# A two-layer hybrid decoder step on 8 cores: the second MLP fed with centred values scaled by the gain, its root applied where the sums leave PSUM, with other banks, buffers and end order

## The diff under test

The LayerNorm ahead of the second MLP is no longer applied to the values that enter it. ScalarE copies each centred chunk, times the gain, into the high part of XQB; VectorE makes the low part. The root, which is one number for each token, is multiplied in after the up product, by VectorE on HS. The LayerNorm's bias goes through the same product as one more column (NTB is NT1 + 2, one bias column and one of zeros), and enters as the bias of a Relu on ScalarE; Square and the high copy follow on ScalarE. The first two up units are computed chunk by chunk side by side as the copies arrive, the third one is split in halves, with the variance between them; the squares are added on VectorE, so that the variance is one product. The residual of this LayerNorm is made later (blocks 2 and 3) and added to the sums in block 4. `later_tiles` gets another split, a different one for ScalarE.

At the end, the down products of block 6 are no longer done behind block 7's up products; `tail` of blocks 6 and 7 comes first, then `head` of both for each half.

Banks are counted one further for all units but `kv` and `q` (the units `v1`, `gw` and `o1` keep theirs). In layer 1's attention three buffers (PT1, PT2, PT3) take turns for the turned probabilities, the fourth value turn goes to banks 6 and 7, and `pooled_out` comes ahead of `d_norm` on VectorE. In layer 0's last MLP block the high and low parts of T_OIN and T_OIN+1 come ahead of and between the root's steps. The offsets of some buffers move by up to 192 bytes.

```diff
-def later_tiles(b):
+def later_tiles(b, rounded=False):
...
+    if rounded:
+        return [[], both[3:5], both[5:6], both[6:8]] if b == 0 else [both[2 * j:2 * j + 2] for j in range(4)] if b < N_HB - 1 \
+            else [both[j:j + 1] for j in range(4)]
+    if b == 0:
+        return [both[0:2], both[2:3], both[3:5], both[5:6]]
+    if b == 1:
+        both = list(range(down_tile(0) + 2, down_tile(0) + 4)) + both
+        return [both[0:3], both[3:5], both[5:8], both[8:]]
...
     if key[0] in ("h", "gc", "gb"):
-        return 6 + u % 2
+        return 6 + (u + 1) % 2
...
-    return 5 + u % 3
+    return 5 + (u + (key[0] not in ("kv", "q"))) % 3
...
                 hidden(b_, g, (0, 1))
+                for t in tiles[0:1]:
+                    w_high(t)
                 ln_root(n)
-                hidden(b_, g, (2, 3))
+                hidden(b_, g, (2,))
+                for t in tiles[1:2]:
+                    w_high(t)
+                hidden(b_, g, (3,))
...
-                                    ((), (), (), (T_OIN,), (T_OIN + 1,), (), (), ()))
+                                    ((T_OIN,), (T_OIN + 1,), (), (), (), (), (), ()))
...
-                    if n and n not in SECOND_D:
-
-                        act.wait_ge(od_mm, VALUES.index(n - 1) + 1)
-                    act.activation((PT2 if n in SECOND_D else PT1)[:, :, :], turned[:, 0:N_BLK, :], ACT.Copy).then_inc(ptd_evac, 1)
+                    if n == 2:
+                        act.wait_ge(po_lo, 1)
+                    if n >= 3:
+
+                        act.wait_ge(od_mm, min(VALUES.index(m) for m in VALUES if m not in ("s1", "s2") and m >= n - 3) + 1)
+                    act.activation(turned_probs(n)[:, :, :], turned[:, 0:N_BLK, :], ACT.Copy).then_inc(ptd_evac, 1)
...
-            for t in range(T_O1 + 5, T_M1 + 8):
+            for t in range(T_O1 + 5, T_M1 + 5):
                 w_high(t)
...
+            for k in range(KC):
+                act.wait_ge(ln_cent, 8 * 4 + k + 1)
+                act.activation(XQB[:, k, 0:NT1], ZQ[:, k, :], ACT.Copy, scale=col(C_G + 8 * norm_of(4) + k)).then_inc(ln_hi, 1)
+                if k:
+                    square(k - 1)
+            square(KC - 1)
...
+            low_sums(0)
+            low_sums(1)
+            w_high(T_M1 + 5)
             ln_root(4)
-            w_high(T_M1 + 9)
-            ln_affine(4, range(KC))
...
+                    link(act.activation(HR[:, n % 2, :], HS[:, n % 2, 0:NT1], ACT.Relu, bias=HS[:, n % 2, NT1:NT1 + 1]))
+                    link(act.activation(HR[:, n % 2, :], HR[:, n % 2, :], ACT.Square))
                     if b_ >= 2:
                         act.wait_ge(down_mm, 4 * (b_ - 2) + j + 1)
                     act.activation(HIDQ[:, b_ % 2, j, 0:NT1], HR[:, n % 2, :], ACT.Copy).then_inc(hidq_hi, 1)
...
             for i in range(N_SLOTS):
+                if i - 1 in GW_AT:
+                    pooled_out(GW_AT[i - 1])
                 if 1 <= i <= len(JOBS_D):
                     d_norm(JOBS_D[i - 1])
-                if i - 1 in GW_AT:
-                    pooled_out(GW_AT[i - 1])
...
+            for k in range(KC + 1):
+                if k < KC:
+                    dve.tensor_tensor(ZQ[:, k, :], ZQ[:, k, :], PS[:, 4, 0:NT1], ALU.subtract).then_inc(ln_cent, 1)
+                if k >= 1:
+                    low_unscaled(k - 1)
             w_low(T_M1 + 2)
+            for k in range(1, KC):
+                add_square(k)
...
+            sums(0)
             w_low(T_M1 + 3)
             ln_root(4)
-            ln_scale(4, range(KC))
...
-                    dve.scalar_tensor_tensor(out=HR[:, n % 2, :], in0=HS[:, n % 2, :], scalar=0.0, in1=HS[:, n % 2, :],
-                                             op0=ALU.max, op1=ALU.mult).then_inc(hr_ready, 1)
+                    dve.tensor_tensor(HS[:, n % 2, :], HS[:, n % 2, :], LRS[1][:, :], ALU.mult).then_inc(hs_ready, 1)
...
             def v1_turn(j):
+                turned = TURN_V if j == 3 else TURN_B
                 result_taken(pe, ("v1", j, 1))
-                if j:
-
-                    pe.wait_ge(v_evac, j)
-                pe.wait_ge(ptd_evac, turns_before_v1(j))
+                if j == 3:
+
+                    result_taken(pe, ("gw", 3))
+                else:
+                    if j:
+
+                        pe.wait_ge(v_evac, j)
+                    pe.wait_ge(ptd_evac, turns_before_v1(j))
...
-                        pe.wait_ge(v_evac, v1_turns_before(n))
+                        pe.wait_ge(v_evac, min(v1_turns_before(n), 3))
...
+                    for k in range(KC):
+                        for j in range(2):
+                            packed(("up1", 0, j), chunks(up_tile(0) + j), XQB, {k: (ln_lo, 8 * 4 + k + 1)}, (k,), NTB)
+                    ready(up_tile(0) + 2)
+                    for part in (range(4), range(4, KC)):
+                        packed(("up1", 0, 2), chunks(up_tile(0) + 2), XQB, None, part, NTB)
+                        if 0 in part:
+                            variance(4)
...
-                if b_ == 1:
+                if b_ == 4:
                     residual()
...
+            for b_ in (N_HB - 2, N_HB - 1):
+                for k in range(4):
+                    ready(down_tile(b_) + k)
+                    pe.wait_ge(hidq_lo, 4 * b_ + k + 1)
+                    for h in range(2):
+                        last = tail(b_, k, h)
             last.then_inc(tail_mm, 1)
             for h in range(2):
+                for b_ in (N_HB - 2, N_HB - 1):
+                    for k in range(4):
+                        last = head(b_, k, h)
```

More of the change, by code:

```diff
@@ L75 @@
 NTAIL = NT1 - P
+NTB = NT1 + 2
 HW, LOW = 192, 256
@@ L421, in build, with turned_probs @@
         TURN_B = TURN.rearrange("p (b f) -> p b f", f=P)
+        TURN_V = PSF[:, 6 * 512:8 * 512].rearrange("p (b f) -> p b f", f=P)
+        def turned_probs(n):
+            return (PT1, PT2, PT3)[n % 3]
         def single_scores(second):
@@ L1080, in _, with square @@
                 act.activation(YQS[:, k:k + 2, 0:NT1], YQ[:, k:k + 2, :], ACT.Copy).then_inc(yq_hi, 1)
-            for t in range(T_O1 + 5, T_M1 + 8):
+            c0 = C_B + 8 * norm_of(4)
+            act.activation(XQB[:, :, NT1:NT1 + 1], COLS[:, c0:c0 + KC].rearrange("p (k a) -> p k a", a=1), ACT.Copy)\
+               .then_inc(bias_hi, 1)
+            for t in range(T_O1 + 5, T_M1 + 5):
                 w_high(t)
-            ln_squares(4)
-            w_high(T_M1 + 8)
+            def square(k):
+                act.activation(LSQ[1][:, k, :], ZQ[:, k, :], ACT.Square).then_inc(ln_sq, 1)
@@ new lines, in _, with low_sums @@
+            for k in range(KC):
[4 more added lines that the diff above has]
+            square(KC - 1)
+            def low_sums(n):
+                key = ("up1", n // 4, n % 4)
+                product_done(act, key)
+                if n >= 2:
+                    result_taken(act, ("up1", (n - 2) // 4, (n - 2) % 4))
+                act.activation(HB[:, n % 2, :], unit_bank(key)[:, NTB:2 * NTB], ACT.Copy).then_inc(b_copy, 1)
@@ L1085, in _ @@
+            low_sums(0)
+            low_sums(1)
+            w_high(T_M1 + 5)
             ln_root(4)
[L1086 to L1089 removed]
+            w_high(T_M1 + 6)
             for b_ in range(N_HB):
[L1091 removed]
+                highs = later_tiles(b_, True)
                 for j in range(4):
                     n = 4 * b_ + j
[L1094 to L1095 removed]
@@ L1701, in _ @@
                         w_low(t)
+                    if b_ == 2:
+                        for k in (2 * j, 2 * j + 1):
+                            dve.scalar_tensor_tensor(out=LT[1][:, k, :], in0=ZQ[:, k, :], scalar=col(gain + k),
+                                                     in1=LRS[1][:, 0:NT1], op0=ALU.mult, op1=ALU.mult).then_inc(ln_norm, 1)
             def token_stats(rows, halves, stats, small, done):
@@ L1785, in product, with packed @@
                     last.then_inc(unit_mm, 1)
-            def packed(key, weights, src, parts=None, some=None):
+            def packed(key, weights, src, parts=None, some=None, half=NT1):
                 nk = len(weights)
@@ L1795, in packed @@
                         pe.wait_ge(*parts[k])
-                    order = ((0, 2 * NT1), (1, NT1)) if k < nk - 1 or nk == 1 else ((1, NT1), (0, 2 * NT1))
+                    order = ((0, 2 * half), (1, half)) if k < nk - 1 or nk == 1 else ((1, half), (0, 2 * half))
                     for n, (a, w) in enumerate(order):
@@ L1995, in variance @@
                     pe.wait_ge(ptd_evac, N_TURN)
-                if l == 0:
-                    pe.wait_ge(ln_acc, 7 * n + 7)
-                    last = pe.matmul(PS[:, 3, 0:w], ONES[:, :], LQS[:, 0:w], start=True, stop=True)
-                else:
-                    for k in range(KC):
-                        pe.wait_ge(ln_sq, 8 * n + k + 1)
-                        last = pe.matmul(PS[:, 3, 0:w], ONES[:, :], LSQ[l][:, k, 0:w], start=(k == 0), stop=(k == KC - 1))
```

(20 more changed lines are left out.)

124 lines of the change are left out of this document (75 added, 49 removed).

## The program it belongs to

```
x = layer_norm(ALPHA * x + mixer(x), ln1_g, ln1_b)
x = layer_norm(ALPHA * x + square(relu(x @ w1)) @ w2, ln2_g, ln2_b)
```

## The kernel as it stood

| what | value |
|---|---|
| median of 3 runs | 1065.82 us (1065.06 to 1068.21) |
| the profiled execution | 1065.71 us |
| its span on the slowest core (core 3) | 1063.9 us |
| spans of the 8 cores | 1060.0 to 1063.9 us |
| TensorE busy | 1028.2 us, 97% of the span |
| VectorE, ScalarE busy | 575.9 us, 446.2 us |
| mean granted TensorE clock, core 3 | 0.990 |

### Its profile

One profiled execution on the slowest core, in us unless ns is written; L12 is line 12 of the kernel. 1 busy time (PEld: TensorE's weight loads), 2 busy tenths in 40 slices (PEclk: granted clock), 3 DMA queues, 4 the chain that ended last, 5 costly groups with the idle time before them and its releaser, 6 DMA issues.

```text
span 1063.9 us, 17153 instructions; the slowest of 8 cores (1060.0 to 1063.9 us)
## 1 busy us (share of the span) xinstructions
PE 1028.2 (97%) x6867; PEld 977.7 (92%) x6867; DVE 575.9 (54%) x1211; ACT 446.2 (42%) x825; POOL 0.2 (0%) x4
## 2 busy tenths in 40 slices
PE   6999999999999999999999999999999987999996
PEld 5998789889999999999999999999998877989895
DVE  4437566365964333434343333357946457967774
ACT  4415533322663505142423324226534566645551
POOL 0000000000000000000000000000000000000000
PEclk9999999999999999999999999999999999899998
DMA  8712123324315332524252414023327948677830
GB/s 238 223 40 86 40 70 86 99 60 120 120 40 119 106 94 80 119 79 120 79 119 61 119 60 99 21 79 80 100 75 218 274 141 266 206 242 221 256 116 26
DMA packets 39426, 127.59 MB, mean 120 GB/s; under 512 B 6564, under 2 KB 10548, under 8 KB 38580
## 3 DMA queue, kind: packets, MB, share of 16 engines
q1 hardware_dynamic: 38772, 118.02, 37.7%
q10 hardware_dynamic: 576, 8.48, 4.1%
HBM read 122.93 MB, written 12.03 MB: 127 GB/s over the span
## 4 chain that ended last, share of the span: by engine, by line
PE 88%; DVE 6%; DMA 2%; ACT 2%; issue 2%; SPq 0%; DVEq 0%; ACTq 0%
PE PS L1782 62%; PE PS L1798 7%; PE PS L1817 5%; PE PS L2217 4%; PE PS L2211 3%; DMA Z<-in_x 1%; PE PS L1863 1%; DVE WSB L1137 1%; PE PS L1941 1%; PE PS L2166 1%; PE PS L1916 1%; DMA WR<-in_w 1%; PE PS L1890 1%; DVE LT L1386 1%; PE PS L2134 0%
## 5 line engine op out<-in xcount | busy, mean ns | idle before, releaser
L1782 PE MATMUL PS<-XS,WSB 128*128 128x324 f32 x1824 | 277.5, 313 | 3.4 <-issue 3.4
L1782 PEld LDWEIGHTS PS<-XS,WSB 128*128 128x128 f32 x1824 | 273.7, 189 | 4.9 <-issue 3.9
L1782 PE MATMUL PS<-XS,WSA 128*128 128x324 f32 (+4 forms) x1392 | 241.6, 332 | 11.6 <-DVE XS L1156 9.2
L1782 PEld LDWEIGHTS PS<-XS,WSA 128*128 128x128 f32 x1392 | 224.1, 189 | 22.9 <-issue 13.5
L1782 PE MATMUL PS<-HID,WSA 128*128 128x324 f32 x1152 | 172.9, 310 | 0.9 <-DVE Z L1314 0.9
L1782 PEld LDWEIGHTS PS<-HID,WSA 128*128 128x128 f32 x1152 | 170.5, 188 | 1.3 <-DVE Z L1314 1.3
L1314 DVE TENSOR_TENSOR Z<-Z,PS 128x324 f32<-128x324 f32 x144 | 70.1, 492 | 117.5 <-PE PS L1782 98.5
L718 ACT ACTIVATE WSA<-WR 128x1024 fp32r<-128x1024 f32 x94 | 97.9, 1050 | 72.7 <-PE PS L1782 45.9
L1137 DVE TENSOR_TENSOR WSA<-WR,WSA 128x1024 fp32r<-128x1024 f32 x95 | 115.8, 1222 | 21.6 <-ACT WSA L718 21.5
L903 ACT ACTIVATE RT<-PS 128x324 f32<-128x324 f32 x64 | 28.2, 440 | 222.1 <-PE PS L1782 222.1
L1397 DVE TENSOR_TENSOR HID<-ST,HID 128x324 fp32r<-128x324 f32 x64 | 31.8, 497 | 142.1 <-ACT HID L912 142.1
(11 more groups left out here) (283 smaller groups left out, 1017.6 us busy)
## 6 DMA issues: line engine op xcount, KB each, us to landing
WR<-in_w SPq DMA_DIRECT2D x179, 512.0 KB, 5.1
out_d_ks<-in_cache_d_k ACTq DMA_DIRECT2D x8, 510.0 KB, 6.4
out_d_vs<-in_cache_d_v ACTq DMA_DIRECT2D x8, 510.0 KB, 8.7
TH<-in_th SPq DMA_DIRECT2D x10, 320.0 KB, 4.2
TBD<-in_tbd SPq DMA_DIRECT2D x3, 1024.0 KB, 7.9
TBS<-in_tbs SPq DMA_DIRECT2D x8, 320.0 KB, 3.9
KCD<-in_kc SPq DMA_DIRECT2D x4, 640.0 KB, 7.6
VCD<-in_vc SPq DMA_DIRECT2D x5, 512.0 KB, 6.1
```

The costliest lines, as they stand in the source:

```text
L1782: last = pe.matmul(unit_bank(key)[:, 0:w], ws(t)[:, a, o:o + P], src[:, b_, k, c0:c0 + w], start=(k == 0 and n == 0), stop=(k == nk - 1 an ...
```

## Expected

TensorE, busy 1028.2 of 1063.9 us, was taken as the bound. From 1065.7, terms 0.7 + 4.2 + 1.8 + 3.1 + 4.4 - 0.6 + 2.0 = 15.6 gave 1050.1 us; own range 1046.5 to 1052.8, 8 in 10 1045.5 to 1055.

## Timing with the edit

Run time went down by 1.5%.

The kernel after took 1050.66 us (median of 4 executions, 1049.45 to 1052.51), the kernel before beside it 1065.64: a ratio of 0.9854, 95% interval 0.9842 to 0.9867. That is 15.6 us less by the ratio of the fast runs and 15.0 by the two medians. The forecast was 1050.1, with 15.6 less. The profiled execution of after took 1049.45 us, its span is 1047.7 us on the slowest core (core 4), and the eight cores end within 2.0 us of each other, where those of before spread over 3.9.

A forecast was written before the change was run, and what follows sets the result against it.

The forecast's parts named there:

- Banks: New bank order in layer 0 and attention's q units: TensorE's waits of 0.74, 2.52 and 0.94 go, with low clock, 5.8 us.
- the 1.7 of clock: Layer 0's out-projection: with the 2.52 us wait gone, the low clock behind it goes too, 1.7 us less.
- Weight copies: Layer 0's last block: copies moved into ScalarE's and VectorE's waits save 1.8 us; bounds 0.85 and 1.8.
- both waits: TensorE's waits of 0.85 and 0.92 us near 735 and 740 in layer 0's last block, claimed to go.
- Attention: Layer 1: pooled output first saves 0.6 us, three buffers and other banks 1.6; 3.1 us with the bank order.
- the bank's 0.9: Layer 1's attention: the wait of 0.94 us at 808.87 for the last q unit's bank goes, 0.9 us.
- End: Behind TensorE's last product: both tails first, so the head's second statistics follow directly, 2.0 us less; bounds 1.5 and 2.1.
- LayerNorm: Ahead of the second MLP: fifth sum and eighth up unit come 4.4 us earlier; bounds 2 and 6.
- 24.4: Ahead of the second MLP: us from first centring to fifth sum, forecast for the kernel after.
- 28.6: Ahead of the second MLP: us from first centring to fifth sum, taken for the kernel before.
- Extra columns: Second MLP: six more columns for each of 256 pairs of matmuls, 1536 columns, 0.6 us slower.
- ScalarE as the bound: Second MLP rival: ScalarE sets the pace from 4.4 us a unit, counted at 3.5; kernel slower, chance 0.04.

The follow-up runs named there:

- c5: The kernel after with banks, layer 0's weight copies, attention and end put back as before, so the second MLP's change alone; ratio to before 0.9985, 1.6 us less.
- c6: The kernel before with ten matmuls into a free bank during TensorE's 2.52 us wait ahead of layer 0's first out-projection; ratio to before 0.9998.
- c10: The kernel after with variance as eight matmuls, earlier ScalarE copies of sums, VectorE's low parts respread, five matmuls filling the pause before up units; ratio to before 0.9828.
- c2: The kernel before with only the moved weight copies of layer 0's last block; ratio to before 0.9995, 0.5 us less.
- c3: The kernel before with only layer 1's attention edits, old banks kept for the q units; ratio to before 0.9984, 1.7 us less.
- c7: The kernel after with the variance as eight matmuls ahead of the third up unit and without VectorE's seven additions; ratio to before 0.9852.

## Looking back

### Where the prediction was right, and where not

The total was right to 0.6 us, and the waits went where it said that they would. Its terms were not all right, and two of its steps failed. That its 15.6 us came out is luck in part: the parts alone give 10.8, and terms that were too large, those of the copies and the LayerNorm above all, make up for a gain that only all parts together bring and that the sum did not have.

- *Banks:* 5.8 forecast, 5.0 measured alone (5.5 in the mean of the cores). Right, but for the 1.7 of clock, a price only of the cores where it falls.
- *Weight copies:* both waits went, as said, 1.8; alone the kernel got 0.5. The step that failed is that time won at TensorE stays won: it was still there at the value projection, and then the mean granted clock was 0.0016 lower, in the profile behind the waits that still stand in attention.
- *Attention:* 2.2 forecast without the bank's 0.9, 1.7 measured (1.87 by the waits). *End:* 2.0 and 2.0.
- *LayerNorm:* the new chain was followed rightly, 24.53 against 24.4, with the pauses in their places. The seven additions took 2.9 and not 2.6, and ScalarE was indeed waited for twice, 0.75 each. The step that failed is the other end of the difference: 28.6 was read on the slowest core, one of two on which the variance started late, behind a weight copy that waited for its DMA (1.6 us), and ran at the low clock (1.7 us). On the other six there were 25.4 to 26.4. The term of 4.4 was sized too large; with the extra columns c5 gives 1.6 instead of 3.8.
- *Extra columns:* 0.6 forecast. Four up units take 8.71 us in place of 8.67, so eight blocks cost 0.3: about half.
- *ScalarE as the bound:* it did not become it, but its point of decision was put at 4.4 us of ScalarE's work for a unit, of which my count was 3.5. It decides at 4.4 us of the turn over both engines, which is at 4.05. The cover is 0.4 us a unit, not 0.9, and in the four units with the residual's values there is none: 4.65.

The five parts alone sum to 5.0 + 0.5 + 1.7 + 2.0 + 1.6 = 10.8 us; together they give 15.6. The intervals of the six ratios, taken together, leave some 2.7 us to either side of the 4.8 between the two: a remainder is shown, its size only roughly. The mean granted clock tells where most of it may be. It is 0.9920 for before. The parts alone change it by 0.0009, -0.0016, -0.0002, 0.0011 and 0.0016, together 0.0018; after has 0.9959, which is 0.0039 more. At some 1061 us the difference of 0.0021 is 2.2 us. This is rough, as the mean also holds the low clock behind TensorE's last product, which costs nothing and is shorter with the new end. And the slowest core lies 2.6 us above the mean of the cores before and 1.2 after (the mean over both measurements, 1.6 and 0.9), 1.4 less. A reading that fits both: low-clock stretches hit some cores here and some there, one edit removes only its own, while some core still has another, and the slowest core pays until all are gone. My sum added what one core had lost, and as that core was the slowest, it came out right for the total though too large for the LayerNorm alone. The account by means is an inference; no run joined two of the parts on the kernel before.

### What to carry to other kernels

Read a wait's price on every core, not on the slowest alone: if the row behind it has two lengths at two granted clocks, the clock is in it, and a gain read from the long one is partly luck of that core. If the row starts at different times on the cores, look for what it stood behind; here it was a copy that waited for its DMA. A pause of TensorE that can't be removed can be filled with matmuls into a free bank, and behind it the clock stayed at 1.00 on all cores in the two places tried here (c6 alone, c10 with other edits), but it pays only where TensorE's pace sets what is late next. And for work moved to an engine with idle time, add up the whole turn with the waits on the other engines, since that, and not its busy share, is what TensorE's pace must cover.

### What was not expected of the hardware

Equal pauses at equal places lower the clock on some cores and not on others. A pause of 2.52 us did so on 13 of 24 cores of c2, c3 and c5, one of 1.41 us on five of eight cores of c7. The Trainium skill (TensorE: Matmul & The Clock Gate, What's actually happening) says that the gate looks at TensorE's recent activity on a schedule of its own, which the kernel's start doesn't reset; the cores that differ here with the same code agree with that.
